# Rotated queries and keys: projected with features on partitions instead of turned by TensorE

## The chip, the cores and the metric

The kernel runs on one core of one Trainium2 chip. The metric is the device time of one execution in microseconds. Three timed runs of the kernel before gave 696.12, 699.95 and 700.84 us, a median of 699.95 us. The profiled execution, from which all durations below are taken, took 699.4 us.

## The reference, cut to what matters

One decoder layer on 512 tokens of width 1024, everything in float32. The part that the change touches is the combined input projection and the rotation of queries and keys:

```python
proj = einsum('bsd,de->bse', h, w_in)          # 1024 -> 4168 columns
q_a, k_a, v_a, q_i, k_i, w_i, q_r, k_r, v_r, g_r = split(proj, ...)
def _rope(x, positions):                       # d = 64 (a, i), d = 128 (r)
    freqs = 10000 ** (-arange(d/2) / (d/2)); ang = positions * freqs
    x1, x2 = x[..., :d/2], x[..., d/2:]
    return concatenate([x1*cos - x2*sin, x2*cos + x1*sin])
```

q_a, k_a (8 heads of 64), q_i (8 indexer heads of 64), k_i (one shared indexer key of 64), q_r and k_r (4 heads of 128) are rotated. k_i travels with w_i, eight weights per query. Then the indexer scores pick 128 keys per query, group A attends over them, group B is a retention with 4 heads, and both are projected back. A mixture of 32 experts follows.

## The kernel before, in words

All instructions stand in an order written out by hand. `Plan` (from L154) makes a list of steps; each engine walks the same list and takes from it what is its own. A step list entry `("unit", kind, block)` is one projection unit of 8 matmuls over the 8 slices of the contraction. Its kinds come in the order qi, kw, ka, qa, va, qr, kr, vr, gr (kw is the indexer key with the weights w_i). Between two units stand pieces of other work: two indexer scores (`idx`, from unit ka 0 to va 3), two attention heads (`att`, `pt`, `pv`, from va 0 on), and retention (`ret`, from gr 0 on). The attention scores of the first heads stand after unit va 0, the retention's after unit gr 0.

**A unit before.** For all kinds but kw, a unit is a block of 128 tokens: the stationary operand is 128 tokens of hT (the normed input with features on partitions), the moving operand 512 columns of the weight chunk (L763). qi has no block 0, since the first 128 queries keep all of their keys. kw is one unit with the weights stationary and 512 tokens moving (L755).

**Rotation before.** The result lies with tokens on partitions. VectorE multiplies it by cosine and by sine into one pair of buffers (L1505), GpSimd adds and subtracts the halves (L2015, L2016), then TensorE turns the 128 x 512 result with four transposes (`turn`, L783), after the next unit, and ScalarE copies it out (`bring`, L1217) to qaT, kaT, qiT, qrT, krT. For kw, ScalarE copies the unit out (L1241), TensorE turns it to tokens on partitions inside unit ka 0 (L772), VectorE rotates it (L1517), GpSimd combines, and TensorE turns it again after unit ka 0.

**What sets the order around it.** Units take the PSUM banks 0 and 1 in turn; a unit waits until VectorE's multiplications have read the unit two before it (`take`, `read_out`). Cosine and sine come from `angles()` (L1454): VectorE runs it after the last read of the turned input (L1487) and ahead of the first rotation, on 128 x 256 tables; ScalarE applies the sine (L1226, L1227) and then issues four small loads (L1228 to L1231). VectorE has in each step after the rotation its share of the adaLN sums (`ada`, L1447: 2 or 3 instructions of 128 x 512 beside the blocks of a kind) and, in the kinds qa and va, four rounds of the key selection (L1530, L1531). SP issues the weights: four chunks of 2 MB lie in a ring, and the load of chunk n waits until chunk n - 4 is used up. So two chunks, 4 MB, start when unit kw is done, and again when unit ka 3 is, when qa 3 is, and so on. The retention's decay table is loaded early (L647) into the second half of `xs`.

The expert part (from L1019) streams 96 MB of weights through seven slots.

Of the kernel before, what the change touches and what calls it, by code (L numbers as in the profile page):

```python
# [21 lines left out]
P = 128  # L22
# [66 lines left out]
ROPE = {"kw": DH, "qi": DH, "qa": DH, "ka": DH, "qr": RDH, "kr": RDH}  # L89
# [4 lines left out]
def first_block(kind):  # L94

    return 1 if kind == "qi" else 0
# [7 lines left out]
PROJECTED = [(kind, b) for kind in KINDS for b in range(first_block(kind), last_block(kind) + 1)]  # L104
# [8 lines left out]
C_ID, C_CAUSAL, C_LT, C_ONES, C_FREQ, C_IOTA = 0, 128, 256, 384, 512, 576  # L113
# [9 lines left out]
def shape_constants():  # L123
# [7 lines left out]
    c[:, C_FREQ:C_FREQ + 64] = np.float32(10000.0) ** (-np.arange(64, dtype=np.float32) / np.float32(64))  # L131
# [22 lines left out]
class Plan:  # L154


    def __init__(self):
# [24 lines left out]
        waiting = None  # L182
# [6 lines left out]
        for n, (s, b) in enumerate(units):  # L189
            name = ("unit", s, b)  # L190
            if waiting == ("turn", "kw", 0):
                use(("kwback",), 7)
# [3 lines left out]
            if waiting:  # L196
                turn(waiting)
                step(*waiting)
                waiting = None
            if s in ROPE:  # L200
                self.rope[name] = len(self.rope)
                waiting = ("turn", s, b)
# [63 lines left out]
def build(nc, t, out):  # L266
# [3 lines left out]
    with ExitStack() as ctx:  # L270
# [24 lines left out]
        posi = sb("posi", NB, I32)  # L295
# [17 lines left out]
        kwT = retbuf[0:KW, 1024:1024 + S]  # L313
# [11 lines left out]
        gr = tail(3).rearrange("p (b e) -> p b e", b=NB)  # L325

# [23 lines left out]
        posf = cols(64, 4)  # L350
# [23 lines left out]
        x_ss, x_sq, x_r, x_n = sem("x_ss"), sem("x_sq"), sem("x_r"), sem("x_n")  # L374
# [4 lines left out]
        rope_ab, roped = sem("rope_ab"), sem("roped")  # L379
# [10 lines left out]
        mix_ss, mix_sq, mix_n = sem("mix_ss"), sem("mix_sq"), sem("mix_n")  # L390
        res_ready, res_ss, res_sq = sem("res_ready"), sem("res_ss"), sem("res_sq")
# [18 lines left out]
        y_ss, y_sq, o_add = sem("y_ss"), sem("y_sq"), sem("o_add")  # L410
        x2_out, y_inv, y_scaled = sem("x2_out"), sem("y_inv"), sem("y_scaled")
        y_back = [sem(f"y_back{b}") for b in range(NB)]
        y_both = [sem(f"y_both{b}") for b in range(NB)]
# [42 lines left out]
        def read_out(use):  # L456
# [6 lines left out]
            if use == ("unit", "kw", 0):  # L463
                return kw_out, 1
            if use == ("kwback",):
                return rope_ab, plan.rope[("unit", "kw", 0)] + 1
# [22 lines left out]
        def used_up(item):  # L489

            kind, what = item
            if kind == "ada":
                return ada_done, what + 1
            if kind == "in":
                return unit_done, plan.unit[("unit", what, last_block(what))] + 1
            return wout_done, NB

# [247 lines left out]
        def _(pe):  # L745
            def chunk_unit(name, b):
                n = AT[("in", name)]
                width = KW if name == "kw" else 512
                w = chunk(n, width)
                if b == first_block(name):  # L750
# [16 lines left out]
            def turn_keys_back():  # L767
# [3 lines left out]
                for b in range(NB):  # L771
                    mm = pe.transpose(o[:, b * KW:(b + 1) * KW], kwT[:, b * P:(b + 1) * P], ident[0:KW, 0:KW])  # L772
# [62 lines left out]
            def idx(b, h):  # L835
# [3 lines left out]
                pe.wait_ge(*brought(("turn", "kw", 0)))  # L839
                pe.wait_ge(*brought(("turn", "qi", b)))  # L840
# [29 lines left out]
            def att_scores(u):  # L870
# [4 lines left out]
                pe.wait_ge(*brought(("turn", "qa", b)))  # L875
# [120 lines left out]
            for s in steps:  # L996
                if s[0] == "unit":
                    chunk_unit(*s[1:])
                elif s[0] == "turn":
                    turn(*s[1:])  # L1000
# [186 lines left out]
        def _(act):  # L1187
            a = nc.scalar
            act.dma_start(cc, t["c"].rearrange("a (p k) -> (a p) k", k=KD)).then_inc(c_in, 16)
            act.dma_start(posi[:, :], t["positions"].rearrange("a (b p) -> (a p) b", p=P),  # L1190
                          allow_slow_non_contiguous=True).then_inc(c_in, 16)
# [3 lines left out]
            act.wait_ge(c_in, 32)  # L1195
# [9 lines left out]
            a.activation(r1, ss1, ACT.Sqrt, bias=eps, scale=1.0 / D).then_inc(x_sq, 1)  # L1205
# [19 lines left out]
            act.wait_ge(ang_ready, 1)  # L1225
            a.activation(sinT[:, :], sinT[:, :], ACT.Sin).then_inc(trig_ready, 1)  # L1226
            a.activation(cosT[:, :], cosT[:, :], ACT.Sin).then_inc(trig_ready, 1)  # L1227
# [902 lines left out]
```

## Time and profile before

| what | value |
|---|---|
| median of three runs | 699.95 us |
| the profiled execution | 699.4 us |
| its span, first to last instruction | 697.6 us |
| TensorE (PE) busy | 640.6 us, 92% |
| VectorE (DVE) busy | 368.7 us, 53% |
| ScalarE (ACT) busy | 177.2 us, 25% |
| GpSimd (POOL) busy | 79.3 us, 11% |
| chain that ended last, share of PE | 82% |

The span is what the engines took; 1.8 us of the execution lie outside it. The projection stretch lasts from 41 to 345 us. In the profile the names PEld and SPq, ACTq, POOLq stand for TensorE's weight loads and for the instructions with which an engine issues a transfer. A float32 matmul is two records of the profile, so a unit has 16.

### The profile page before, as it was taken

What the parts mean: (1) busy time and instruction counts of PE and PEld (TensorE: products, weight loads), DVE (VectorE), ACT (ScalarE), POOL (GpSimd) and SP (SyncE); (2) the same over time, 40 slices, a digit from 0 to 9 for tenths busy, and PEclk for the clock granted to TensorE, in tenths of its full rate; (3) what the DMA queues carried; (4) which work ended last, traced back from release to release, by engine and by line L of the source; (5) the groups of instructions that cost most, each with busy time, mean ns of one, the idle gap of its engine ahead of it and who ended that gap; (6) DMA issues with size and microseconds to landing.
All of it is one profiled execution on the core that took longest, in us unless ns stands there. A gap on an engine that the chain in (4) does not pass through costs nothing.

```text
span 697.6 us, 7155 instructions
## 1 busy us (share of the span) xinstructions
PE 640.6 (92%) x2464; PEld 303.7 (44%) x2464; DVE 368.7 (53%) x733; ACT 177.2 (25%) x360; POOL 79.3 (11%) x96
## 2 busy tenths in 40 slices
PE   1599999999999999999979999989999999998883
PEld 1364444444344444455644457433434453333331
DVE  4864366998776764416883335872232423242055
ACT  1430111134233443541121223112221212121023
POOL 1012121210011111000000000111211121110101
PEclk9999999999999999999989997999999999998997
DMA  9994706060704225070098219799999999999996
GB/s 319 394 384 150 245 7 235 2 239 1 241 1 149 94 62 181 1 249 31 25 385 343 91 60 351 277 366 394 419 419 420 420 419 418 420 417 413 409 410 143
DMA packets 53139, 174.45 MB, mean 250 GB/s; under 512 B 10224, under 2 KB 10224, under 8 KB 42224
## 3 DMA queue, kind: packets, MB, share of 16 engines
q1 hardware_dynamic: 45136, 160.29, 59.6%
q0 software_dynamic: 6160, 12.10, 5.4%
q10 hardware_dynamic: 1808, 1.61, 0.7%
q8 instruction: 20, 0.33, 0.2%
q14 instruction: 15, 0.12, 0.0%
HBM read 168.20 MB, written 15.21 MB: 263 GB/s over the span
## 4 chain that ended last, share of the span: by engine, by line
PE 82%; DVE 6%; DMA 5%; issue 3%; ACT 2%; SPq 1%; DVEq 0%; ACTq 0%; POOLq 0%
PE psum L763 31%; PE psum L1053 14%; PE psum L1114 8%; PE psum L919 7%; DMA both_bufs<-pair_rows 3%; DVE work L1447 2%; PE psum L1026 2%; PE psum L876 2%; PE psum L896 2%; PE psum L884 2%; PE psum L841 2%; PE psum L833 1%; PE psum L850 1%; PE psum L783 1%; PE psum L904 1%
## 5 line engine op out<-in xcount | busy, mean ns | idle before, releaser
L763 PE MATMUL psum<-ring,hT 128*128 128x512 f32 x496 | 221.2, 599 | 0.0
L763 PEld LDWEIGHTS psum<-ring,hT 128*128 128x128 f32 x496 | 92.6, 191 | 115.9 <-issue 115.5
L1053 PE MATMUL psum<-ring,hT 128*64 128x512 f32 (+2 forms) x320 | 92.2, 594 | 2.2 <-DMA ring<-in_w_up_exp 1.8
L1879 DVE TENSOR_SCALAR work<-work 128x256 f32<-128x256 f32 x16 | 4.7, 291 | 101.6 <-PE psum L1063 75.8
L1053 PEld LDWEIGHTS psum<-ring,hT 128*64 128x64 f32 (+2 forms) x320 | 31.7, 142 | 49.2 <-issue 46.3
L1447 DVE SCALAR_TENSOR_TENSOR rows<-ring,sm,rows 128x512 f32<-128x512 f32 x64 | 51.0, 797 | 1.7
L1335 ACT ACTIVATE work<-psum 128x256 f32<-128x256 f32 x17 | 6.5, 384 | 146.8 <-PE psum L1053 146.8
L1114 PE MATMUL psum<-ring,work 128*64 128x512 f32 (+1 forms) x160 | 40.1, 598 | 0.7 <-ACT work L1341 0.7
L2015 POOL TENSOR_TENSOR both_bufs<-both_bufs 128x256 f32<-128x256 f32 (+1 forms) x21 | 17.0, 809 | 175.7 <-DVE both_bufs L1505 145.1
L1053 PE MATMUL psum<-both_bufs,hT 128*64 128x512 f32 x64 | 31.0, 641 | 3.3 <-issue 3.3
L2062 POOL DMA_INDIRECT pair_rows<-work,pid_t x16 | 16.0, 1000 | 153.2 <-DVE work L1891 153.2
L1505 DVE TENSOR_TENSOR both_bufs<-psum,cosT 128x512 f32<-128x512 f32 x19 | 13.1, 692 | 37.8 <-PE psum L763 28.6
L919 PE MATMUL psum<-ring,hT 128*128 128x512 f32 x64 | 30.8, 629 | 0.7 <-ACT hT L1217 0.7
L1053 PE MATMUL psum<-xs,hT 128*64 128x512 f32 x64 | 31.0, 641 | 0.0
L1217 ACT ACTIVATE work<-psum 128x512 f32<-128x512 f32 x20 | 11.4, 592 | 72.8 <-PE psum L783 71.8
L1776 DVE CUSTOM_DVE_ANT_0 xs<-psum,score 128x256 f32<-128x256 f32 (+2 forms) x24 | 12.4, 556 | 33.0 <-PE psum L876 33.0
L793 PE MATMUL psum<-cst,work 128*64 128x1 f32 x64 | 8.3, 259 | 23.3 <-DVE work L1447 23.3
L919 PE MATMUL psum<-ring,work 128*128 128x512 f32 x64 | 28.7, 593 | 0.9 <-ACT work L1289 0.9
L1891 DVE TENSOR_SCALAR work<-psum,sinT 128x512 f32<-128x512 f32 x17 | 12.8, 751 | 30.5 <-PE psum L1114 26.0
L1881 DVE RECIPROCAL work<-work 128x256 f32<-128x256 f32 x16 | 28.1, 1753 | 0.5
L1053 PE MATMUL psum<-rows,hT 128*64 128x512 f32 x64 | 28.2, 593 | 0.0
L1530 DVE MAX8 sm<-score 128x8 f32<-128x256 f32 (+2 forms) x48 | 26.7, 556 | 1.2
(310 smaller groups left out, 881.7 us busy)
## 6 DMA issues: line engine op xcount, KB each, us to landing
ring<-in_w_down_exp SPq DMA_DIRECT2D x20, 1024.0 KB, 18.2
ring<-in_w_in SPq DMA_DIRECT2D x8, 2048.0 KB, 9.4
ring<-in_w_ada SPq DMA_DIRECT2D x8, 2048.0 KB, 14.0
ring<-in_w_gate_exp SPq DMA_DIRECT2D x14, 1024.0 KB, 19.9
ring<-in_w_up_exp SPq DMA_DIRECT2D x14, 1024.0 KB, 22.8
ring<-in_w_ada SPq DMA_DIRECT2D x7, 1024.0 KB, 13.7
ring<-in_w_gate_exp SPq DMA_DIRECT2D x12, 512.0 KB, 15.2
ring<-in_w_up_exp SPq DMA_DIRECT2D x12, 512.0 KB, 15.7
```

The lines of the kernel that those rows point to most:

```text
L763: mm = pe.matmul(o[:, 0:width], hT3[:, k, b * P:(b + 1) * P], w[:, k, :], start=(k == 0), stop=(k == KD - 1))
L841: pe.matmul(o[:, 0:n], qiT[lo:lo + DH, h // 2, b * P:(b + 1) * P], kiT[lo:lo + DH, 0:n], start=True, stop=True).then_inc(sc_done, 1)
L876: pe.matmul(o[:, 0:n], qaT[lo:lo + DH, h // 2, b * P:(b + 1) * P], kaT[lo:lo + DH, h // 2, 0:n], start=True, stop=True).then_inc(sc_done, 1)
L884: mm = pe.transpose(o[:, j * P:(j + 1) * P], PEX[u % 2][:, j * P:(j + 1) * P], ident)
L919: mm = pe.matmul(o[:, :], mixed, w[:, k, :], start=(k == 0), stop=(k == KD - 1))
L1053: mm = pe.matmul(o[rows, :], XT[u % 2][:, k, rows], both(GU_SLOT[place])[:, k, :, :], start=(k == 0), stop=(k == KD - 1))
L1114: mm = pe.matmul(o[rows, :], HT[u % 2][:, i, rows], down_of(DOWN_SLOT[place])[:, i, n * 512:(n + 1) * 512], start=(i == 0), stop=(i == KF ...
L1447: ins = v.scalar_tensor_tensor(out=acc, in0=w[:, k, :], scalar=sc_[:, k:k + 1], in1=acc, op0=ALU.mult, op1=ALU.add)
L1530: link(v.max(top8, m))
L1881: v.reciprocal(e, e).then_inc(gu_step, 1)
L2015: g.tensor_tensor(dst[:, :, 0, :], xc[:, :, 0, :], xs_[:, :, 1, :], ALU.subtract)
L2062: g.indirect_dma_start(out=y_dram, out_offset=bass.IndirectOffsetOnAxis(ap=pid_t[:, u:u + 1], axis=0), in_=YO[u % 2], in_offset=None, boun ...
```

## The change

All six rotated kinds are now projected with the weights stationary (128 of the 512 columns) and the tokens moving, so the unit's result has features on partitions, as qaT and the others need it. qi gets four units, one for each 128 columns, of 384 tokens each; the other kinds have four units of 512 tokens. No `turn` remains.

The partner of a feature in the rotation now lies 32 (or 64) partitions away. VectorE multiplies the unit by cosine straight into its destination and by a signed sine into a buffer CROSS; ScalarE issues transfers from SBUF to SBUF that swap the partners' partitions, CROSS to SWAPPED: four of 32 partitions for qi, kw, ka and qa, two of 64 for qr and kr, 68 in all. GpSimd adds SWAPPED to the destination. CROSS and SWAPPED have two buffers each, so VectorE's rotation r waits for GpSimd's addition r - 2.

The tables are 128 x 512 for each of two head widths, so `angles()` computes four times as many elements. The positions arrive as a broadcast row of 256 KB instead of 2 KB. The tables lie where the decay table was; it is loaded after the chunk for gr, once all rotations are done. The indexer scores now wait for `rotated("kw")`, the attention scores for `rotated("qa")`, all four units of it, where they waited for their own block.

```diff
 def chunk_unit(name, b):
...
-                if name == "kw":
-                    for k in range(KD):
-                        mm = pe.matmul(o[0:KW, :], w[:, k, :], hT3[:, k, :], start=(k == 0), stop=(k == KD - 1))
-                    mm.then_inc(unit_done, 1)
-                    return
+                at = tokens(name)
                 for k in range(KD):
-                    if (name, b) == ("ka", 0) and k == KD // 4:
-                        turn_keys_back()
                     if (name, b) == PROJECTED[0]:
                         pe.wait_ge(*read_out(("x", k)))
-                    mm = pe.matmul(o[:, 0:width], hT3[:, k, b * P:(b + 1) * P], w[:, k, :], start=(k == 0),
-                                   stop=(k == KD - 1))
+                    if (name, b) == ("ka", 0) and k == KD // 4:
+                        turn_weights_back()
+                    if name == "kw":
+                        mm = pe.matmul(o[0:KW, :], w[:, k, :], hT3[:, k, :], start=(k == 0), stop=(k == KD - 1))
+                    elif name in TURNED:
+                        mm = pe.matmul(o[:, at], w[:, k, b * P:(b + 1) * P], hT3[:, k, at], start=(k == 0),
+                                       stop=(k == KD - 1))
+                    else:
+                        mm = pe.matmul(o[:, :], hT3[:, k, b * P:(b + 1) * P], w[:, k, :], start=(k == 0),
+                                       stop=(k == KD - 1))
                 mm.then_inc(unit_done, 1)
...
-            def turn(name, b):
-
-                use = ("turn", name, b)
-                r = plan.rope[("unit", name, b)]
-                o = take(pe, use)
-                pe.wait_ge(roped, r + 1)
-                src = ropebuf[:, 1024 + (r % 2) * 512:1536 + (r % 2) * 512]
-                for c in range(4):
-                    mm = pe.transpose(o[:, c * P:(c + 1) * P], src[:, c * P:(c + 1) * P], ident)
-                mm.then_inc(tp_done, 1)
...
-                pe.wait_ge(*brought(("turn", "kw", 0)))
-                pe.wait_ge(*brought(("turn", "qi", b)))
+                pe.wait_ge(*rotated("kw"))
...
-                    pe.wait_ge(*brought(("turn", "kr", NB - 1)))
+                    pe.wait_ge(*rotated("kr"))
...
-                pe.wait_ge(*brought(("turn", "qa", b)))
+                pe.wait_ge(*rotated("qa"))
... ScalarE
-            act.dma_start(posi[:, :], t["positions"].rearrange("a (b p) -> (a p) b", p=P),
-                          allow_slow_non_contiguous=True).then_inc(c_in, 16)
+            act.dma_start(posi, prow(t["positions"], S)).then_inc(pos_in, 16)
...
-            act.wait_ge(c_in, 32)
+            act.wait_ge(c_in, 16)
...
+            def swap(s):
+
+                kind = s[1]
+                r, at = plan.rope[s], tokens(kind)
+                act.wait_ge(rope_ab, r + 1)
+                if r >= 2:
+                    act.wait_ge(roped, r - 1)
+                rows = pieces(kind)
+                for n, here in enumerate(rows):
+                    there = rows[(n ^ 1) % 2] if kind == "kw" else rows[n ^ 1]
+                    act.dma_start(SWAPPED[r % 2][here, at], CROSS[r % 2][there, at]).then_inc(swapped[r % 2], 16)
+
...
-                    a.activation(kwT, bank(s)[0:KW, :], ACT.Copy).then_inc(kw_out, 1)
+                    a.activation(head_wts, bank(s)[DH:KW, :], ACT.Copy).then_inc(kw_out, 1)
...
-                elif s[0] == "turn":
-                    name, b = s[1:]
-                    if name == "kw":
-                        bring(s, kiT)
-                    else:
-                        bring(s, into[name][:, :, b * P:(b + 1) * P])
+                elif s[0] == "sums" and s[1] in TURNED:
+                    swap(("unit",) + s[1:])
... VectorE, angles()
+                dve.wait_ge(pos_in, 16)
+                link(v.tensor_copy(posf, posi))
+                for n in range(2):
+                    cos, sin = trig[:, n, 0, :], trig[:, n, 1, :]
+                    link(v.tensor_scalar(sin, posf, cst[:, C_TRIG + 2 * n:C_TRIG + 2 * n + 1], None, ALU.mult))
+                    link(v.tensor_scalar(turns, sin, 1.0 / (2 * math.pi), MAGIC, ALU.mult, ALU.add))
+                    link(v.tensor_scalar(turns, turns, MAGIC, None, ALU.subtract))
+                    for part in TWO_PI:
+                        link(v.scalar_tensor_tensor(out=sin, in0=turns, scalar=-part, in1=sin, op0=ALU.mult, op1=ALU.add))
+                    link(v.tensor_scalar(sin, sin, 3.1415925, -3.1415925, ALU.min, ALU.max))
+                    link(v.scalar_tensor_tensor(out=cos, in0=sin, scalar=-1.0, in1=sin, op0=ALU.mult, op1=ALU.min))
+                    v.tensor_scalar(cos, cos, math.pi / 2, None, ALU.add).then_inc(ang_ready, 1)
... VectorE, rotate(s)
+                dve.wait_ge(trig_ready, 2 * table + 2)
+                if r >= 2:
+                    dve.wait_ge(roped, r - 1)
+                if kind == "kw":
+                    dve.wait_ge(kw_out, 1)
...
+                o = bank(s)[rows, at]
+                v.tensor_tensor(dst[rows, at], o, trig[rows, table, 0, at], ALU.mult)
+                if kind == "kw":
+                    v.tensor_tensor(dst[DH:2 * DH, :], o, trig[rows, table, 0, :], ALU.mult)
+                v.tensor_tensor(CROSS[r % 2][rows, at], o, trig[rows, table, 1, at], ALU.mult).then_inc(rope_ab, 1)
... GpSimd, rotate(s)
+                pool.wait_ge(rope_ab, r + 1)
+                pool.wait_ge(swapped[r % 2], swaps_to(r))
+                g.tensor_tensor(dst, dst, SWAPPED[r % 2][:, at], ALU.add).then_inc(roped, 1)
... SP
-                if (kind, what) == ("in", "ka"):
-                    sp.wait_ge(x_n, NB)
+                if (kind, what) == ("in", "gr"):
+                    sp.wait_ge(rope_ab, len(plan.rope))
                     sp.dma_start(xs[:, 2048:4096], t["decay"]).then_inc(decay_in, 16)
```

The rest of the diff renames semaphores and moves constants.

## Rows read from the trace of the kernel before

**Rows 1.** Busy time by stretch: length, each engine's busy (instructions), granted clock, DMA share, GB/s.

```profile
420.00:690.00 270.00, 252.63 (x1103) 109.44 (x1102) 109.76 (x237) 58.63 (x114) 38.49 (x38) 0.96 0.98 390
```

**Rows 2.** Groups by line, TensorE, up to 370 us: the turns.

```profile
L783 PE MATMUL psum<-cst,both_bufs 128*128 128x128 f32 x80 | 12.0, 273 | 0.0
```

**Rows 3.** Timeline of TensorE, qi units and kw: start, length, instruction.

```profile
41.01 13.90 PE L763 MATMUL psum<-ring,hT 128*128 128x512 f32 x32
54.74 0.60 PE L783 MATMUL psum<-cst,both_bufs 128*128 128x128 f32 x4
55.18 7.03 PE L763 MATMUL psum<-ring,hT 128*128 128x512 f32 x16
...
62.48 4.03 PE L755 MATMUL psum<-hT,ring 128*72 128x512 f32 x9
```

**Rows 4.** Groups by line and shape: matmuls of 384 columns.

```profile
L850 PE MATMUL psum<-ring 128*128 128x384 f32 x8 | 3.2, 486 | 0.0
```

**Rows 5.** Timeline of VectorE up to the first rotation.

```profile
28.32 0.49 DVE L1445 TENSOR_SCALAR work<-ring,sm 128x512 f32<-128x512 f32 x1 [1.00 <-DMA ring<-in_w_ada]
...
32.38 3.12 DVE L1447 SCALAR_TENSOR_TENSOR work<-ring,sm,work 128x512 f32<-128x512 f32 x4 [0.48 <-DMA ring<-in_w_ada]
...
39.31 2.96 DVE L1487 TENSOR_SCALAR hT<-psum,sm 128x512 f32<-128x512 f32 x4 [0.65 <-PE psum L813]
```

**Rows 6.** Chain that ended last, its first piece: start, length.

```profile
1.18 7.31 DMA posi<-in_positions
```

**Rows 7.** Timeline: cost of a late MOD 2 and MOD 3 and the unit behind each.

```profile
104.05 1.96 PE L833 MATMUL psum<-rows,cst 128*128 128x512 f32 x4 [0.56 <-ACT both_bufs L1257]
105.84 7.03 PE L763 MATMUL psum<-ring,hT 128*128 128x512 f32 x16
...
180.15 2.62 PE L833 MATMUL psum<-rows,cst 128*128 128x512 f32 x4 [1.42 <-DVE sm L1776]
182.57 8.11 PE L763 MATMUL psum<-ring,hT 128*128 128x512 f32 x16
```

**Rows 8.** Busy by stretch again: the granted clock at 182 us.

```profile
182.00:183.00 1.00, 1.00 (x2) 0.39 (x2) 0.93 (x4) 0.03 (x1) 0.00 (x0) 0.50 1.04 403
```

**Rows 9.** Timeline of unit kw's end to the first indexer scores, several engines.

```profile
69.55 0.59 ACT L1241 ACTIVATE both_bufs<-psum 72x512 f32<-72x512 f32 x1 [6.27 <-PE psum L755]
...
78.30 0.79 PE L841 MATMUL psum<-work 64*128 64x256 f32 x4 [0.73 <-issue]
...
79.21 0.72 POOL L2016 TENSOR_TENSOR both_bufs<-both_bufs 128x256 f32<-128x256 f32 x1
```

**Rows 10.** Timeline of ScalarE: one of its DMA issues.

```profile
47.16 0.45 ACTq L1230 DMA_DIRECT2D rb<-in_b_group  x1
```

**Rows 11.** DMA issues: what, issuer, KB, us to landing (at 107.6, 187.9, 321, 46.3 us).

```profile
rows<-in_b_ada POOLq DMA_DIRECT2D x1, 4.0 KB, 5.2
rows<-in_b_ada POOLq DMA_DIRECT2D x1, 4.0 KB, 3.4
work<-in_g_post_ffn ACTq DMA_DIRECT2D x1, 512.0 KB, 3.7
rows<-in_g_post_mix ACTq DMA_DIRECT2D x1, 512.0 KB, 7.3
```

**Rows 12.** Timeline of the qa units to the first attention scores, several engines.

```profile
112.91 0.69 DVE L1505 TENSOR_TENSOR both_bufs<-psum,cosT 128x512 f32<-128x512 f32 x1 [4.50 <-PE psum L763]
...
134.20 2.67 DVE L1447 SCALAR_TENSOR_TENSOR rows<-ring,sm,rows 128x512 f32<-128x512 f32 x3
...
137.94 0.54 SPq L640 DMA_DIRECT2D ring<-in_w_in  x1
...
140.71 0.69 DVE L1505 TENSOR_TENSOR both_bufs<-psum,cosT 128x512 f32<-128x512 f32 x1
...
148.43 0.97 PE L876 MATMUL psum<-work 64*128 64x128 f32 x4 [0.68 <-ACT both_bufs L1257]
...
160.26 2.32 DVE L1447 SCALAR_TENSOR_TENSOR rows<-ring,sm,rows 128x512 f32<-128x512 f32 x3
```

More of the change, by code:

```diff
@@ L88 @@
 KW = DH + HEADS
-ROPE = {"kw": DH, "qi": DH, "qa": DH, "ka": DH, "qr": RDH, "kr": RDH}
 KINDS = ["qi", "kw", "ka", "qa", "va", "qr", "kr", "vr", "gr"]
-def first_block(kind):
-    return 1 if kind == "qi" else 0
+TURNED = ("qi", "kw", "ka", "qa", "qr", "kr")
 def last_block(kind):
     return 0 if kind == "kw" else NB - 1
-PROJECTED = [(kind, b) for kind in KINDS for b in range(first_block(kind), last_block(kind) + 1)]
+PROJECTED = [(kind, b) for kind in KINDS for b in range(last_block(kind) + 1)]
 ITEMS = ([("ada", 0), ("ada", 1), ("ada", 2), ("ada", 3), ("in", "qi"), ("in", "kw"), ("ada", 4), ("in", "ka"),
@@ L190, in __init__ @@
             name = ("unit", s, b)
-            if waiting == ("turn", "kw", 0):
+            if (s, b) == ("ka", 0):
                 use(("kwback",), 7)
@@ L312, in build @@
         kiT = work[:, 8192:8704]
-        kwT = retbuf[0:KW, 1024:1024 + S]
+        head_wts = retbuf[DH:KW, 0:S]
+        into = {"qi": qiT, "ka": kaT, "qa": qaT}
+        trig = xs[:, 2048:4096].rearrange("p (n f t) -> p n f t", n=2, f=2)
+        posi = ropebuf[:, 0:S].bitcast(I32)
+        posf, turns = xs[:, 0:S], xs[:, S:2 * S]
+        CROSS = [ropebuf[:, i * S:(i + 1) * S] for i in range(2)]
+        SWAPPED = [ropebuf[:, (2 + i) * S:(3 + i) * S] for i in range(2)]
         decay = xs[:, 2048:4096].rearrange("p (h t) -> p h t", h=RHEADS)
@@ L325, in build @@
         gr = tail(3).rearrange("p (b e) -> p b e", b=NB)
+        into.update(qr=qrT, kr=krT)
         def chunk(n, cols=512):
@@ L496, in used_up, with rotated, pieces, swaps_to @@
             return wout_done, NB
+        def rotated(kind):
+            return roped, plan.rope[("unit", kind, last_block(kind))] + 1
+        def pieces(kind):
+            half = (RDH if kind in ("qr", "kr") else DH) // 2
+            return [slice(at, at + half) for at in range(0, P, half)]
+        def swaps_to(r):
+            return sum(16 * len(pieces(u[1])) for u, n in plan.rope.items() if n <= r and n % 2 == r % 2)
+        def tokens(kind):
+            return slice(P if kind == "qi" else 0, S)
         def brought(use):
@@ L1506, in rotate @@
[L1506 to L1519 removed]
+                kind, g = s[1:]
@@ new lines, in rotate @@
+                r, at = plan.rope[s], tokens(kind)
+                table = 1 if kind in ("qr", "kr") else 0
+                rows = slice(0, DH if kind == "kw" else P)
+                dst = kiT if kind == "kw" else into[kind][:, g, :]
+                dve.wait_ge(unit_done, plan.unit[s] + 1)
+                dve.wait_ge(trig_ready, 2 * table + 2)
[3 more added lines that the diff above has]
+                    dve.wait_ge(kw_out, 1)
@@ new lines, in rotate @@
+                if (kind, g) == ("ka", 0):
+                    dve.wait_ge(kw_turned, 1)
+                    back = bank(("kwback",))[:, 0:NB * HEADS].rearrange("p (b h) -> p b h", b=NB)
+                    link(v.tensor_scalar(wi, back, IDX_SCALE, None, ALU.mult))
+                o = bank(s)[rows, at]
+                v.tensor_tensor(dst[rows, at], o, trig[rows, table, 0, at], ALU.mult)
+                if kind == "kw":
+                    v.tensor_tensor(dst[DH:2 * DH, :], o, trig[rows, table, 0, :], ALU.mult)
@@ L1786, in _ @@
                     kind, b = s[1:]
-                    piece = b - first_block(kind)
-                    if kind != "kw" and piece < NB - 1:
-                        ada(ADA_BESIDE[kind], piece, NB - 1)
+                    if kind != "kw" and b < NB - 1:
+                        ada(ADA_BESIDE[kind], b, NB - 1)
                 elif s[0] == "keys":
@@ L1997, in rotate @@
             def rotate(s):
[L1998 to L2017 removed]
+                kind, b = s[1:]
+                r, at = plan.rope[s], tokens(kind)
+                dst = (kiT if kind == "kw" else into[kind][:, b, :])[:, at]
+                pool.wait_ge(rope_ab, r + 1)
+                pool.wait_ge(swapped[r % 2], swaps_to(r))
+                g.tensor_tensor(dst, dst, SWAPPED[r % 2][:, at], ALU.add).then_inc(roped, 1)
             def bias(m):
@@ L2021, in bias @@
                 pool.dma_start(accB[0:1, :], b_ada[m:m + 1, :]).then_inc(bias_in, 16)
-            turns = [("turn",) + s[1:] for s in plan.rope]
             g.memset(accB, 0.0).then_inc(accB_clear, 1)
```

138 lines of the change are left out of this document (35 added, 103 removed).

## The prediction

> **What bounds the kernel now.** I read the page's busy shares first, then the groups of TensorE by line, then the timeline of each engine around the steps that the diff touches. TensorE runs without gaps through the projection stretch, so each microsecond taken off its queue there moves the rest, unless a new wait takes it back. The experts' stretch runs on its transfers [rows 1]: their share is 0.98 and the rate 390 GB/s. Its loads start when slots of the projection are used up, so what happens before it shifts it as a whole and is kept.
>
> **What goes.** There are 80 transposes, four for each of 20 turns [rows 2]. A unit is 16 records: 32 of them take 54.74 - 41.01 = 13.73 us, 0.429 each, 6.86 a unit. From one unit to the next with a turn between are 62.48 - 55.18 = 7.30 us [rows 3]. A turn is thus 0.44 us of TensorE's queue (the 0.60 of its row overlaps the unit behind), and 20 are **8.8 us**. The copies of ScalarE that go lay beside TensorE and save nothing more. qi's four units of 384 columns replace three of 512: from 128 to 384 columns the mean grows from 273 to 486 ns [rows 2, 4], 107 ns for each 128, so a record of 384 takes 0.322, a unit 5.15, and four as much as three before.
>
> I follow four points and give each as a shift against the trace of before. The turns are counted at the points: two ahead of unit kw, two between it and the first indexer scores, three in ka, five from there to the first attention scores, eight in qr and kr.
>
> **The head.** The positions' load ends the chain's first piece [rows 6], and VectorE no longer waits for it. But VectorE later stands idle for weights anyway [rows 5], so an earlier start gains nothing. The load is 256 KB, 0.7 us at the rate of [rows 1], against many tiny pieces now: I take +0.3, ends 0 and 0.7.
>
> **The tables.** VectorE's last piece of hT ends at 42.3. Then `angles()` runs ahead of any rotation: one conversion (0.5, as a TENSOR_SCALAR of this size, 0.49), and per table five of that kind at 0.52 with the link and four SCALAR_TENSOR_TENSOR at 3.12 / 4 = 0.78 [rows 5], which is 5.7, so 11.4 for both: 54.2. Rotation qi 0 adds two products of 384 columns, about 1.1 (a 512 one is 0.69 [rows 12]): 55.3. TensorE has only two banks: it ends qi 1 at 41.0 + 2 x 5.15 = 51.3 and stands 4.0 us. With two more units kw starts at 65.6 instead of 62.48 [rows 3]: **+3.1**, the two turns included. Before, the wait was covered: the tables were a quarter of the size. ScalarE's sines of the first table lie beside the second. Behind it, ScalarE issues its four loads ahead of the first swap; that delays swap qi 0, which rotation qi 2 needs, to about 62, and kw's bank only at 65.6.
>
> **The clock.** After a wait of 1.42 us with little work ahead of it, TensorE's granted clock fell to 0.50 of 2.4 GHz, 1.2 GHz [rows 8], and the MOD and the unit behind took 2.62 + 8.11 instead of 1.96 + 7.03 [rows 7]: 1.7 us. The wait of 0.56 cost nothing. A wait of 4.0 is well past both: **+1.7**; the ends are 0 and 3.4.
>
> **Unit kw to the indexer scores.** The new path, from kw's end at 69.5: ScalarE's copy 0.6 [rows 9], three products of VectorE 1.9, then four issues of ScalarE at 0.47 apiece [rows 10], the last begun at 73.5, its landing, and GpSimd's 128 x 512, twice 0.72 [rows 9], 1.4. No transfer from SBUF to SBUF is in the trace. The nearest rows: 512 KB on ScalarE's queue land in 3.7 when it is quiet [rows 11], less 1.1 for the bytes is 2.6. But two chunks, 4 MB, start when kw ends. A 4 KB load took 5.2 under such a burst and 3.4 outside [rows 11], +1.8; four small ones share it, so I take 4.6. The scores start at 79.5 instead of 78.30 [rows 9]: **+1.2**, turns included; TensorE stands 2.9 us, so the clock costs **+1.7** again. Ends: a quiet landing gives 77.5, -0.8 and no clock loss; a swap that waits for the whole burst (4.19 MB at 390 GB/s, 10.7 us, from about 72) gives 84.2, +5.9. I stay near the 5.2 row, as that is a small transfer issued into a burst. The 7.3 of the 512 KB load in a burst [rows 11] says the same for its size.
>
> The Trainium skill, DMA: Bandwidth & Descriptors, section Queues, rings and completion order, says that each DMA engine goes round the queues packet by packet. By that alone a swap would hardly notice the burst: the quiet ends, one of the rivals below. The 5.2 and 7.3 speak against "hardly".
>
> **ka.** Three turns less: **-1.3**. The swaps have two unit periods, 16 us, and need about 9.
>
> **qa to the attention scores.** VectorE sets the pace here: from rotation qa 0 at 112.91 to qa 3 at 140.71 it has no gap [rows 12], while TensorE's unit qa 3 is done before 137.94, when SP issues the next chunk. One part gets lighter. GpSimd's additions lie over the adaLN sums now, which take 2.67 against 2.32 later without GpSimd [rows 12]; in the new order they come some 6 us later, over the key selection. With about 0.3 from the indexer sums I take 0.65 for each of three units, 1.9 (ends 0 and 1.9). Rotation qa 3 then ends at 140.1, the last issue begins at 141.5, lands at 146.1 in the next burst, and GpSimd is done at 147.6 against 148.43 [rows 12]: **-0.8**. TensorE would be there at 148.43 - 0.68 - 5 x 0.44 = 145.5, so it waits 2 us; about an even chance for the clock, a bit more: **+1.0**. All five turns are lost to this wait. Ends: quiet, 145.5, so -2.4 at most; behind the whole burst, without the 1.9, +3.
>
> [...]
>
> **qr and kr.** Eight turns: **-3.5**. Two swaps a unit lie in ScalarE's wait for VectorE; `kr` has four units of vr before it is read, and the decay table as much.
>
> **The sum.** 3.1 + 0.3 + 1.7 + 1.2 + 1.7 - 1.3 - 0.8 + 1.0 - 3.5 = +3.4. Against the profiled execution's 699.4 that is 702.8; that execution stands 0.55 under the median of 699.95, so I say **703**.
>
> **The rivals.** A change under 1% can hardly be told from none here.
> - *Quiet swaps.* Kw -2.0 and no clock loss, qa -1.6 and none: 703 - 6.3, about 697. For it: 64 KB are small. Against: the 5.2. 22%.
> - *Swaps wait for the bursts.* Both critical swaps are issued 2 to 5 us after 4 MB: kw +4.7 over the forecast, qa +2.7, clock +0.7: 711, slower. It decides once a landing takes over 8 us. For it: the 512 KB load landed only as the burst before it was drained. 18%.
> - *The turns' time is won.* If the tables are done by 51 and swaps land quietly, 8.8 go and 0.3 comes: 691. Against: eleven microseconds of rows on an engine in order. 8%.
> - *A 384-column unit costs as much as one of 512*, so the change adds a unit: +6.9, of which the first stall absorbs 3.4: 706. Rows 4 speak against it. 4%.
> - The forecast: 48%.
>
> **The numbers.** The forecast alone would hold 699 to 707 (landings a microsecond either way, one clock loss more or less). The range takes the quiet ends and the burst's: 696 to 711. Faster by over 1% (under 693): the third rival and little else, 0.10. Slower by over 1% (over 707): nearly all of the second, some of the forecast with both clock losses at their upper ends, a little of the fourth: 0.24. Within 1%: 0.66.
>
> **What would show it.** L783 gone; TensorE idle near 51 to 55 and VectorE without a gap there; the clock at 0.5 behind it; the first indexer scores released by GpSimd, some 10 us after kw's end; landings of the swaps near 4.5 us with bursts and 2.6 without; the first attention scores released by GpSimd; the experts' stretch as long as before. Wrong it would be if the first stall is under 2 us, or a landing under a burst is under 3 or over 8.

## The result, and the profile after

The changed kernel takes **711.05 us** (median of five runs, 705.74 to 713.66) where the kernel before, in the runs beside it, takes 699.58 (five runs, 696.12 to 700.84): a ratio of 1.0173, with a 95% interval of 1.0135 to 1.0212. It is slower by 1.7%. The forecast was 703, within 1% of before, and its range ended at 711.

The profiled execution is the quickest of the five: 705.74 us, span 703.9, mean granted clock 0.973. The other four stand at 0.959 to 0.963. So its trace explains the loss up to the end of the projection and too little behind that; I come back to it. From the page:

```profile
PE 630.0 (89%) x2400; PEld 295.9 (42%) x2400; DVE 371.0 (53%) x742; ACT 167.3 (24%) x342; POOL 71.4 (10%) x75
...
PE 69%; DMA 9%; DVE 9%; SPq 4%; issue 4%; ACT 2%; ACTq 1%; POOL 1%; DVEq 0%; POOLq 0%
...
L1999 POOL TENSOR_TENSOR work<-work,both_bufs 128x512 f32<-128x512 f32 (+1 forms) x13 | 15.7, 1210 | 144.2 <-DMA both_bufs<-both_bufs 131.9
```

TensorE is busy 10.6 us less, as removing the turns should make it, and the span is 6.3 us longer. TensorE's share of the chain fell from 82% to 69%; transfers, VectorE and SPq hold what it lost. GpSimd's additions waited 131.9 us for the swaps. Most of that is mere waiting for the next unit; two of the waits are not, and they show on TensorE. Its timeline (start, duration, and in brackets the idle time before and its releaser):

```profile
42.57 10.49 PE L772 MATMUL psum<-hT,ring 128*128 128x384 f32 x32
55.58 10.59 PE L772 MATMUL psum<-hT,ring 128*128 128x384 f32 x32 [2.52 <-DVE both_bufs L1517]
66.01 7.03 PE L770 MATMUL psum<-hT,ring 128*72 128x512 f32 x16
85.85 1.32 PE L842 MATMUL psum<-work 64*128 64x256 f32 x4 [5.41 <-POOL work L1999]
87.09 9.75 PE L772 MATMUL psum<-hT,ring 128*128 128x512 f32 x16
...
163.21 0.89 PE L877 MATMUL psum<-work 64*128 64x128 f32 x4 [8.27 <-POOL work L1999]
164.03 8.83 PE L775 MATMUL psum<-ring,hT 128*128 128x512 f32 x16
...
196.55 1.95 PE L835 MATMUL psum<-rows,cst 128*128 128x512 f32 x4 [1.42 <-DVE sm L1772]
...
347.94 7.03 PE L775 MATMUL psum<-ring,hT 128*128 128x512 f32 x16
```

Three new stalls, of 2.52, 5.41 and 8.27 us, and two units of about 9 us where 7.1 is usual. Set against the same points of before:

| stretch | forecast | measured | from |
|---|---|---|---|
| to unit kw | +3.4 | +3.5 | 66.01 - 62.48 [rows 3] |
| clock behind the tables | +1.7 | 0 | two units take 10.59, the two before the stall 10.49 |
| kw to the indexer scores | +1.2 | +4.0 | 85.85 - 78.30 [rows 9], less 3.5 |
| clock behind that | +1.7 | +3.1 | 9.75 - 7.13 and 1.32 - 0.79 |
| ka | -1.3 | -1.3 | three turns |
| qa to the attention scores | -0.8 | +5.4 | 163.21 - 148.43 [rows 12], less the +9.4 at MOD 2 (113.43 - 104.05 [rows 7]) |
| clock behind that | +1.0 | +1.7 | 8.83 - 7.13 |
| MOD 3 | 0 | -1.7 | the loss of [rows 7] did not recur |
| qr and kr | -3.5 | -3.6 | eight turns; the shift behind MOD 3 is +14.7 |
| sum, at the last unit gr | +3.4 | +11.1 | the trace: 347.94, and 336.90 before, is +11.0 |

So +11.0 stands when the projection ends, close to the 11.5 between the medians. In this execution 4.7 us are given back later, where it fares better with the clock than the profile of before (one unit of the output projection takes 7.13 against 9.21). The profile of the ninth experiment, whose median is 710.46, keeps 8.81 there and ends at 709.68.

**The first new wait.** SP's, ScalarE's and GpSimd's instructions between kw and the scores, from three timelines:

```profile
73.07 0.54 SPq L651 DMA_DIRECT2D ring<-in_w_in  x1
73.65 0.67 SPq L647 DMA_DIRECT2D ring<-in_w_ada  x1
73.07 0.59 ACT L1252 ACTIVATE both_bufs<-psum 8x512 f32<-8x512 f32 x1 [17.11 <-PE psum L770]
75.90 2.52 ACTq L1243 DMA_DIRECT2D both_bufs<-both_bufs  x4
84.44 1.26 POOL L1999 TENSOR_TENSOR work<-work,both_bufs 128x512 f32<-128x512 f32 x1 [6.92 <-DMA both_bufs<-both_bufs]
```

The end of kw starts two chunk loads (4 MB) at 73.1 and the chain of kw. The four transfers of its swap, 64 KB each, are issued from 75.90 on; the last issue begins about 77.8, and the addition starts 6.6 us later. I call this time, from the last issue to the addition, the landing.

**The second new wait** has two parts. The chain of waits of this stretch (start, duration, what):

```profile
115.42 6.59 DMA both_bufs<-both_bufs
...
122.14 1.21 POOL work L1999
123.36 5.23 DMA rows<-in_b_ada
...
129.50 1.77 DVE rows L1454
...
154.02 0.51 ACTq L1243
...
155.21 0.61 ACTq L1243
155.85 5.75 DMA both_bufs<-both_bufs
161.73 1.34 POOL work L1999
```

GpSimd issues the load of `b_ada`, the bias of the adaLN sums, in order behind its addition for ka 3. The addition waits for a swap that lands under a burst at 122.0, so the load is issued at 123.36, and VectorE stands for it:

```profile
123.36 0.55 POOL L2003 DMA_DIRECT2D rows<-in_b_ada  x1
128.71 2.55 DVE L1454 SCALAR_TENSOR_TENSOR rows<-ring,sm,rows 128x512 f32<-128x512 f32 x2 [3.99 <-DMA rows<-in_b_ada]
137.73 2.33 DVE L1454 SCALAR_TENSOR_TENSOR rows<-ring,sm,rows 128x512 f32<-128x512 f32 x3
152.70 0.69 DVE L1514 TENSOR_TENSOR work<-psum,xs 128x512 f32<-128x512 f32 x1
```

From there VectorE has no gap up to rotation qa 3 at 152.70, so all 3.99 us arrive at the scores. Then comes the second swap under a burst: 5.75 us in the chain, a landing of 5.9.

### The profile page after: what moved, and what is told of

It reads as the page before. It is cut to its first block, busy times and chain, and to the rows that moved or that the text cites. A ratio compares the mean times of both kernels' runs of the same rounds, so it can differ in the third digit from the quotient of the medians.

```text
span 703.9 us, 7083 instructions
## 1 busy us (share of the span) xinstructions
PE 630.0 (89%) x2400; PEld 295.9 (42%) x2400; DVE 371.0 (53%) x742; ACT 167.3 (24%) x342; POOL 71.4 (10%) x75
## 4 chain that ended last, share of the span: by engine, by line
PE 69%; DMA 9%; DVE 9%; SPq 4%; issue 4%; ACT 2%; ACTq 1%; POOL 1%; DVEq 0%; POOLq 0%
PE psum L1052 14%; PE psum L772 13%; PE psum L775 11%; PE psum L1113 8%; PE psum L920 7%; DMA both_bufs<-pair_rows 3%; DMA both_bufs<-both_bufs 3%; DMA ring<-in_w_ada 2%; SPq L647 2%; PE psum L1025 2%; PE psum L877 2%; PE psum L897 2%; PE psum L885 1%; SPq L554 1%; PE psum L851 1%
## 5 line engine op out<-in xcount | busy, mean ns | idle before, releaser
L772 PE MATMUL psum<-hT,ring 128*128 128x512 f32 (+1 forms) x320 | 137.8, 585 | 2.5 <-DVE both_bufs L1517 2.5
L1052 PE MATMUL psum<-ring,hT 128*64 128x512 f32 (+2 forms) x320 | 94.0, 618 | 3.7 <-DMA ring<-in_w_up_exp 2.5
L772 PEld LDWEIGHTS psum<-hT,ring 128*128 128x128 f32 x320 | 60.5, 193 | 73.2 <-issue 60.9
L775 PE MATMUL psum<-ring,hT 128*128 128x512 f32 x192 | 86.9, 606 | 0.0
L775 PEld LDWEIGHTS psum<-ring,hT 128*128 128x128 f32 x192 | 36.3, 194 | 45.7 <-issue 45.4
L1454 DVE SCALAR_TENSOR_TENSOR rows<-ring,sm,rows 128x512 f32<-128x512 f32 x64 | 49.3, 771 | 9.2 <-DMA rows<-in_b_ada 7.5
L1052 PE MATMUL psum<-both_bufs,hT 128*64 128x512 f32 x64 | 28.2, 594 | 3.7 <-issue 3.7
L1999 POOL TENSOR_TENSOR work<-work,both_bufs 128x512 f32<-128x512 f32 (+1 forms) x13 | 15.7, 1210 | 144.2 <-DMA both_bufs<-both_bufs 131.9
L920 PE MATMUL psum<-ring,hT 128*128 128x512 f32 x64 | 28.7, 594 | 0.7 <-ACT hT L1215 0.7
L1052 PE MATMUL psum<-xs,hT 128*64 128x512 f32 x64 | 28.2, 594 | 0.0
L1264 ACT ACTIVATE both_bufs<-psum 128x256 f32<-128x256 f32 (+2 forms) x24 | 10.5, 488 | 70.4 <-PE psum L842 62.4
## 6 DMA issues: line engine op xcount, KB each, us to landing
ring<-in_w_in SPq DMA_DIRECT2D x8, 2048.0 KB, 10.7
```

Of the source, the lines that this page charges most:

```text
L772: mm = pe.matmul(o[:, at], w[:, k, b * P:(b + 1) * P], hT3[:, k, at], start=(k == 0), stop=(k == KD - 1))
L775: mm = pe.matmul(o[:, :], hT3[:, k, b * P:(b + 1) * P], w[:, k, :], start=(k == 0), stop=(k == KD - 1))
L920: mm = pe.matmul(o[:, :], mixed, w[:, k, :], start=(k == 0), stop=(k == KD - 1))
L1052: mm = pe.matmul(o[rows, :], XT[u % 2][:, k, rows], both(GU_SLOT[place])[:, k, :, :], start=(k == 0), stop=(k == KD - 1))
L1454: ins = v.scalar_tensor_tensor(out=acc, in0=w[:, k, :], scalar=sc_[:, k:k + 1], in1=acc, op0=ALU.mult, op1=ALU.add)
L1999: g.tensor_tensor(dst, dst, SWAPPED[r % 2][:, at], ALU.add).then_inc(roped, 1)
```

## The experiments

Each time stands with its ratio to the kernel before, run beside it on the same chip, and the 95% interval of the ratio; the changed kernel's is 1.0173 [1.0135, 1.0212]. One per cent is 7 us. Gains are differences of ratios, so each is uncertain by 3 to 5 us.

**1. The attention scores wait for their own block** of qa, not for all four.

```diff
-                pe.wait_ge(*rotated("qa"))
+                pe.wait_ge(roped, plan.rope[("unit", "qa", h // 2)] + 1)
```

> The changed kernel, but the attention scores of heads 2c and 2c+1 wait for the rotation of qa's unit c alone, which is all that they read, instead of all four units. If the wait for the last swap was what held TensorE (8.3 us, and 1.7 us of a lower clock behind it), this gives about 10 us. If VectorE, which was late by itself when the scores began (it reached the first softmax product only 2.2 us before they came), then sets the pace up to MOD 3, only about 5 us come back and the wait moves to MOD 3. If the swaps are not the cause at all, nothing.

Measured: 705.86 us (10 runs), ratio 1.0090 [1.0059, 1.0122]: some 5 to 6 us back.

```profile
159.91 1.28 PE L877 MATMUL psum<-work 64*128 64x128 f32 x4 [3.05 <-ACT both_bufs L1264]
161.12 9.43 PE L775 MATMUL psum<-ring,hT 128*128 128x512 f32 x16
```

The wait is 3.05 instead of 8.27, and its releaser is no longer GpSimd. It is ScalarE's copy of an indexer score's PSUM bank. That copy (159.27) stands in ScalarE's order behind the four issues of swap qa 3 (156.29 to 158.73), and these wait for VectorE's rotation: the pace that `b_ada` delays (VectorE stands 4.39 us for it here). The strict wait was a real part, but not all of it, and a clock loss remains.

**2. The bias load ahead of the addition.** GpSimd issues `bias(3)` before it waits for the swap of ka 3 (and `bias(5)` before that of kr 3).

```diff
+                if s in (("unit", "ka", NB - 1), ("unit", "kr", NB - 1)):
+                    bias(3 if s[1] == "ka" else 5)
...
-                if s[0] == "MOD" and s[1] < 5:
-                    bias(s[1] + 1)
+                if s == ("MOD", 3):
+                    bias(4)
```

> The changed kernel, but GpSimd issues the loads of b_ada for the sums behind ka and kr before the addition of the last unit of ka and kr instead of behind it. Theory: the addition waits for its swap, so the load behind it on GpSimd's queue came late, VectorE stood 4.0 us for it, and all of that reached the attention scores: 4 us come back. Rival: the scores wait for the swap's landing under the burst of weights anyway, and VectorE's 4 us are hidden: 0 to 1 us.

Measured: 705.55 us (5 runs), ratio 1.0109 [1.0070, 1.0147].

```profile
159.29 0.91 PE L877 MATMUL psum<-work 64*128 64x128 f32 x4 [4.20 <-POOL work L1999]
```

The wait falls from 8.27 to 4.20, about what VectorE had stood. Counted from MOD 2, swap qa 3 is issued 4.9 us earlier, and its landing takes 6.7 us instead of 5.9. This names the step that the forecast lacked.

**3. kw ahead of qi**, so that its swaps have four units of cover.

```diff
-KINDS = ["qi", "kw", "ka", "qa", "va", "qr", "kr", "vr", "gr"]
+KINDS = ["kw", "qi", "ka", "qa", "va", "qr", "kr", "vr", "gr"]
```

The chunks are loaded in that order too, and the indexer scores wait for their own block of qi.

> The changed kernel with unit kw and its chunk ahead of the qi units, and the indexer scores waiting for their own qi unit. Theory: the path from kw's end to the indexer scores (copy, products, swap under the burst, addition) is what made TensorE stand 5.4 us, and 2.6 us of the slower clock followed: about 8 us come back. Rival: the wait only moves to the last qi unit, or VectorE's pace in qa takes the gain: 0 to 3 us.

Measured: 705.29 us (5 runs), ratio 1.0117 [1.0071, 1.0162].

```profile
59.97 19.16 PE L772 MATMUL psum<-hT,ring 128*128 128x384 f32 x52 [4.32 <-DVE both_bufs L1517]
158.85 0.89 PE L877 MATMUL psum<-work 64*128 64x128 f32 x4 [8.23 <-POOL work L1999]
```

No wait stands before the indexer scores any more, but only about 4 of the 8.5 us of wait and clock come back. The stall for the tables grew from 2.52 to 4.32, and the wait before the attention scores is untouched. Its own part works; the stall that it lengthens takes 1.8 us. The clock is lost behind that stall too, which the profile of the changed kernel was spared. The row gives the stretch, its length and TensorE's busy time, the granted clock, the DMA share and GB/s:

```profile
61.00:62.00 1.00, 1.00 (x3) 0.50 0.87 314
```

The clock stands at 0.50 from 61 to 63 us and comes back before 64, about 3.4 us at half the clock in all: another 1.7 us. The ratio's interval overlaps that of the changed kernel, so the gain by itself is not clear of noise.

**4. The bursts held back.** SP waits with the loads of the chunks qa and qr until the critical rotation before them (kw, qa) is combined. Nothing else is changed: the swaps, the bias and the waits are as they were.

```diff
+                    if (kind, what) in (("in", "qa"), ("in", "qr")):
+                        sp.wait_ge(*rotated({"qa": "kw", "qr": "qa"}[what]))
```

> The changed kernel, but SP issues the 4 MB behind kw only when kw is rotated, and the 4 MB behind qa only when qa is; nothing else changes. Theory: the bursts make the two critical swaps land late, 6.6 and 5.8 us after the last issue: without them about 2.6, which gives 4 us at kw with some of the 2.6 us of clock, and 3 us at qa, 7 to 10 us in all. Rival: the swaps cost this by themselves: the landings stay and nothing is gained.

Measured: 699.33 us (10 runs), ratio **1.0029** [1.0005, 1.0053]: about 10 us, the largest effect of a single edit. From its timelines:

```profile
76.68 2.44 ACTq L1245 DMA_DIRECT2D both_bufs<-both_bufs  x4
80.65 1.26 POOL L2001 TENSOR_TENSOR work<-work,both_bufs 128x512 f32<-128x512 f32 x1 [3.14 <-DMA both_bufs<-both_bufs]
82.00 0.54 SPq L653 DMA_DIRECT2D ring<-in_w_in  x1
82.06 0.79 PE L844 MATMUL psum<-work 64*128 64x256 f32 x4 [0.84 <-POOL work L2001]
152.71 0.88 PE L879 MATMUL psum<-work 64*128 64x128 f32 x4 [4.70 <-POOL work L2001]
```

The last issue begins at 78.5 and the addition starts at 80.65: the same swap takes **2.1 us** when nothing else moves, 6.6 under the burst. The wait of 5.41 is 0.84, and no clock is lost behind it (the unit takes 7.13). The loads start at 82.0 instead of 73.1, and no later wait for a chunk takes the gain back. The second wait is 4.70, as VectorE still stands 4.1 for the bias; its swap too lands in 2.1 (the last issue begins at 149.2, the addition at 151.30).

**5. The turns, priced.** The kernel before, with every turn's four transposes done twice.

```diff
-                for c in range(4):
+                for c in (0, 1, 2, 3, 0, 1, 2, 3):
```

> The kernel before, with each of the 20 turns done twice into the same bank (160 transposes instead of 80). Theory: TensorE's queue sets the pace and a turn costs it 0.44 us, so this adds 8.8 us, ratio 1.0125, which is also what removing them could give at most. Rival: part of each turn lies in waits that are there anyway (for VectorE, for the scores), and it adds under 5 us.

Measured: 705.52 us (8 runs), ratio 1.0098 [1.0064, 1.0133]: +6.8 us, interval 4.5 to 9.3.

```profile
55.10 7.03 PE L763 MATMUL psum<-ring,hT 128*128 128x512 f32 x16
...
62.84 7.03 PE L755 MATMUL psum<-hT,ring 128*72 128x512 f32 x16
```

From one unit to the next are now 7.74 us, 0.44 more than in [rows 3]. The forecast's 0.44 a turn stands, and its 8.8 us lie inside the interval.

**6. Experiments 1, 2 and 3 together.**

> The changed kernel with the edits of e1, e2 and e3 together (own unit of qa, bias load first, unit kw first). Theory: the three waits are separate, so their gains add, up to VectorE's pace in qa and va: only the late tables (4 us), one clock loss and the later start (1.5 us) stand against 8.8 us of turns: 697 against before's 699.5 or so, ratio 0.995 to 1.0. Rival: VectorE sets the pace from qa to MOD 3, so that e1 and e2 overlap, and the ratio stays above 1.003.

Measured: 694.29 us (10 runs), ratio 0.9961 [0.9929, 0.9992]. The three gained 5.8, 4.5 and 3.9 us alone, 14.2, and gain 14.8 together: they add, as far as gains this uncertain can tell.

```profile
151.31 0.97 PE L877 MATMUL psum<-work 64*128 64x128 f32 x4 [0.68 <-ACT both_bufs L1264]
```

The wait before the attention scores is the 0.68 that the kernel before has in [rows 12]; the stall for the tables, 4.54, is what is left.

**7. All of that, and the tables apart.** The second table (for heads of 128, which qr needs first) is computed behind rotation qi 3, and the positions are loaded behind the input.

```diff
-            act.dma_start(posi, prow(t["positions"], S)).then_inc(pos_in, 16)
... behind the loads of the input
+            act.dma_start(posi, prow(t["positions"], S)).then_inc(pos_in, 16)
...
-            angles()
+            angles(0)
...
+                    if (kind, b) == ("qi", NB - 1):
+                        angles(1)
```

> e6, with the second table computed only after rotation qi 3 and the positions loaded only after x has landed. Theory: the first table is ready when unit two is done, so the stall of 4.3 us and its clock loss go, and the 256 KB no longer push the weights back (1.5 us): 5 to 7 us less than e6, ratio 0.985 to 0.992. Rival: the second table now delays VectorE in ka and nothing is won.

Measured: 689.32 us (4 runs), ratio 0.9888 [0.9833, 0.9942]. The stall for the tables is 0.70.

**8. The same with the order of before and the loads held** (experiments 1, 2, 4 and the two edits of 7).

> The changed kernel in its own order of units (kw behind qi), with e1, e2, the held loads of e4, and the two edits of e7. Theory: with the held loads the path behind kw leaves under 1 us, so this is as fast as e7 within 2 us. Rival: the held weights come late for qa or qr and it is over 3 us slower than e7.

Measured: **688.17 us** (4 runs), ratio **0.9870** [0.9809, 0.9931]. It beats both kernels; from experiment 7 it can't be told apart.

```profile
40.90 20.81 PE L775 MATMUL psum<-hT,ring 128*128 128x384 f32 x64
...
76.81 0.79 PE L845 MATMUL psum<-work 64*128 64x256 f32 x4 [0.84 <-POOL work L2008]
143.46 0.97 PE L880 MATMUL psum<-work 64*128 64x128 f32 x4 [0.68 <-ACT both_bufs L1270]
249.94 1.96 PE L838 MATMUL psum<-rows,cst 128*128 128x512 f32 x4 [0.74 <-DVE sm L1779]
```

The four units of qi run without a gap, and both waits are short. At MOD 4 it stands 9.9 us ahead of the kernel before (259.84 there). Of that, 1.7 is the clock loss of [rows 7] that this profile lacks; 8.2 is nearly the price of the 19 turns ahead of that point, 8.4. This is the time that the change was able to win.

**9. The positions late, alone.**

> The changed kernel, but ScalarE issues the 256 KB load of the positions only once x has landed. Theory: the broadcast row delays x (which landed at 29.1 us instead of 27.0) and through it the first unit (42.6 instead of 41.0): x lands at 27 again, the first unit starts at 41.0 to 41.6, and 1.0 to 1.6 us come back. Rival: x's landing varies by that much from run to run, and the first unit starts near 42.6 still.

Measured: 710.46 us (4 runs), ratio 1.0192 [1.0142, 1.0241]: no gain in the time. The trace has ScalarE's first square of the input at 27.19 instead of 29.07, the first unit at 42.04 instead of 42.57, and later the clock loss of 1.7 behind the tables that the profile of the changed kernel was spared. Over all profiles the first square begins at 28.16 to 29.07 with the broadcast ahead of the input and at 26.77 to 27.19 without. What the early broadcast costs the head is seen; that it costs the end anything is not.

**10. The waits filled.** Six and nine idle matmuls of 128 x 512 ahead of the two waits, into a bank that nobody reads.

> The changed kernel with TensorE kept at work in the two long waits: 6 float32 matmuls of 128 x 512 into a free bank ahead of the wait for kw, 9 ahead of the wait for qa. They compute nothing that is read. Theory: the units behind the waits were slow since the granted clock had fallen to half: they take 7.1 us again instead of 9.75 and 8.8, and the time falls by 3 to 4 us, while the waits stay as they are. Rival: the units are slow for another reason, or the filling takes longer than the waits: nothing, or slower.

Measured: 706.37 us (4 runs), ratio 1.0161 [1.0096, 1.0225].

```profile
82.20 5.31 PE L910 MATMUL psum<-cst 128*128 128x512 f32 x12
87.93 0.77 PE L845 MATMUL psum<-work 64*128 64x256 f32 x4 [0.41 <-POOL work L2004]
88.63 7.13 PE L773 MATMUL psum<-hT,ring 128*128 128x512 f32 x16
...
155.51 7.99 PE L910 MATMUL psum<-cst 128*128 128x512 f32 x18 [1.64 <-ACT both_bufs L1269]
159.86 1.27 POOL L2004 TENSOR_TENSOR work<-work,both_bufs 128x512 f32<-128x512 f32 x1 [7.61 <-DMA both_bufs<-both_bufs]
```

The unit behind takes 7.13, not 9.75, and the one behind the attention scores (163.85) 7.13, not 8.83: that the long units come from idleness is shown, by adding activity and nothing else. The second filling is too long, though: it ends at 163.5, while GpSimd's addition is done at 161.1, so it takes back 2.3 of the 4.8 us. In the time the gain of 3 to 4 us is not shown. The ratio moved by 0.0012, which two such intervals can't tell from nothing or from the expected 0.005. The same profile lost 1.7 behind the tables, where nothing was filled.

**11. The tables apart, alone.**

> The changed kernel with the second table computed behind rotation qi 3 and its sines behind the swap of kw. Theory: the stall ahead of qi 2 (2.5 us) and, in the runs in which it falls, the loss of clock there (1.7 us in three of four profiles) go: 2.5 to 4 us come back. Rival: the second table now stands in the way of kw's products or of ka's, and the wait for the indexer scores grows by as much: nothing.

Measured: 706.93 us (4 runs), ratio 1.0115 [1.0054, 1.0177]: about 4 us, though the interval overlaps that of the changed kernel.

```profile
83.90 1.32 PE L843 MATMUL psum<-work 64*128 64x256 f32 x4 [5.65 <-POOL work L2006]
```

Unit kw starts at 63.82 instead of 66.01, so the stall of 2.5 is gone, and with it the clock loss that several profiles have behind it. The next wait is as long as before: no wait behind it absorbs the gain.

## Why the prediction was wrong

**Right, and shown:** the price of a turn (experiment 5); the four units of 384 columns, two of which take 10.5 us; that the tables stall TensorE and that kw's swap and the attention scores release it late; the sum at unit kw; ka, qr and kr; GpSimd's additions no longer beside the adaLN sums of qa 1 and qa 2 (three sums take 2.33 against 2.67 in [rows 12]); the experts' stretch.

Beside qa 0 it came otherwise: GpSimd's addition (129.45 to 130.7) lay over one of the delayed adaLN sums, which took 1.77 us (129.50 in the chain above) where its neighbour took 0.76. The Trainium skill, SBUF — State Buffer, section SBUF: two separate sides, says that a VectorE instruction with two SBUF inputs and a GpSimd instruction that reads SBUF shut each other out for a whole instruction. The trace agrees: the sum reads two tensors of SBUF and took 1.0 us more beside an addition of 1.25.

**The step that failed most: "qa to the attention scores",** -0.8 forecast, +5.4 measured. It had VectorE set the pace from rotation qa 0 to qa 3, which held, but followed only VectorE's own instructions. It did not ask what GpSimd's queue holds behind an addition that now waits for a transfer. It holds the bias load, and VectorE stood 3.99 us for it. Experiment 2 moves this load (and its fellow behind kr) and nothing else. Of the other 2.2, 1.3 are the landing (5.9 for 4.6), 0.4 the issues, and 0.5 VectorE's: the 1.0 of the sum beside the addition, less some 0.5 that its other work was lighter than forecast.

**The term mis-sized: the landing under a burst in "Unit kw to the indexer scores".** Forecast 4.6, measured 6.6; and ScalarE's issues, 2.52 for four, came out at 0.61 apiece behind the first where I took 0.47. Of the 2.8 us that the step was off, the landing is 2.0, the issues 0.4, and ScalarE's copy and VectorE's products with the gaps between them 0.4 (2.9 from kw's end to the first issue, for 2.5). The 4.6 was put together from a quiet landing of 2.6 and 1.8 more for the burst. The quiet part was too long (2.1, experiment 4) and the burst's much too short (4.5). The 1.8 was the difference of two 4 KB loads in [rows 11], and one of them was misread. The load at 187.9 us that took 3.4 was not outside a burst. In the profile of before (length; PE, PEld, DVE, ACT and POOL busy; granted clock, DMA share, GB/s):

```profile
186.00:188.00 2.00, 2.00 (x6) 0.82 (x5) 1.70 (x3) 0.00 (x0) 0.14 (x1) 1.00 1.04 393
```

It was issued into the end of one, so the difference says little of what a burst costs. The 512 KB load of 7.3 us was the better neighbour.

The Trainium skill, DMA: Bandwidth & Descriptors, section Queues, rings and completion order, says that the DMA engines go round their queues packet by packet. By that alone a swap would have landed nearly as fast under the burst, and the first wait would have been near the 0.84 of experiment 4. The traces do not bear this out: 2.1 quiet, 6.6 and 5.9 with 4 MB on SP's queue. The same page, section Anatomy of one DMA — SWDGE (gpsimd) path, puts the fixed cost of a transfer on GpSimd's path at about 2.0 us. The quiet 2.1, for transfers that ScalarE issues, is close to it.

**The clock.** Behind the waits of 5.41 and 8.27 the trace lost 3.1 and 1.7 us, together 4.8 where I had 2.7; behind the 2.52 none, where I had 1.7. This last is the luck of one execution: in the profiles of experiments 1, 2, 4, 9 and 10, with the same stall at 2.15 to 2.52, the two units behind it take 12.28 instead of 10.59, which is the 1.7. Stretches of the changed kernel (length, TensorE's busy time, granted clock, DMA share, GB/s):

```profile
75.00:85.00 10.00, 5.44 (x14) 1.00 1.02 325
85.00:86.00 1.00, 0.15 (x2) 0.78 1.06 389
86.00:87.00 1.00, 1.00 (x4) 0.50 1.04 383
...
91.00:97.00 6.00, 6.00 (x14) 0.88 0.03 7
...
161.00:163.00 2.00, 0.00 (x0) 0.50 0.52 183
```

At the first wait the clock falls to 1.2 GHz as the wait ends and comes back some 5 us into the unit, so the work pays, not the idleness. The longer second wait holds part of the slow time itself: the clock is at 0.50 before it ends and comes back 3.4 us into the unit, so less is lost there.

**Two misses that cancel.** The head came out at +1.6 (first unit 42.57, 41.01 before) for +0.3, the tables' stall at 2.52 for 4.0: VectorE's tables take 10.7 us (43.77 to 54.51) where I took 11.9, its long instructions 0.71 for 0.78 and its short ones 0.46 with the link for 0.52. The sum at kw was right, its parts were not.

**The rivals.** 711 is the time of the rival in which swaps wait for the whole burst, but its mechanism is not what happened. It was to decide once a landing takes over 8 us; they take 6.6 and 5.9. The first swap has landed at 84.4, and the DMA share is still 1.06 and 1.04 up to 87 us. The second lands at 161.6, just as its burst ends (a share of 0.52 from 161 to 163), which alone would fit the rival; in experiment 2 the same swap has landed at 157.9 and the DMA share is still 1.06 after 159 us (the same columns as above, with the number of matmuls in brackets):

```profile
159.00:160.00 1.00, 0.71 (x4) 0.56 1.06 389
```

The change is slow by a landing in between, by the load behind the addition, and by the clock. "Quiet swaps" is what experiment 4 makes of it by one edit. "The turns' time is won" (691) is what experiments 7 and 8 make of it.

**Open:** what the filled waits of experiment 10 save at the end, if anything; and why executions of the same kernel lose the clock at different places.

## What to carry to other kernels

When a step is given a wait for a transfer, read on in the same queue: what stands behind it there, and who needs that. And when the end of one step starts both a burst of loads and the transfer on the critical path, hold the burst until the small transfer has landed, if the ring has slack: two waits of SP were worth 10 us here, more than the 8.8 us of the 80 transposes that the change removed.

## What the runs showed of the hardware

- A swap between partitions, four transfers of 64 KB each, lands 2.1 us after its last issue when nothing else moves (experiment 4, twice). With two 2 MB loads on SP's queue it takes 6.6 and 5.9 in the changed kernel, and 5.8 to 7.0 over the profiles of experiments 1, 2, 3, 9, 10 and 11.
- ScalarE's issues in a row of four take mostly 2.44 to 2.54 us together, 0.61 each behind the first.
- A broadcast of 256 KB issued ahead of the input delays it by 1.0 to 2.3 us (first square at 28.16 to 29.07 in eight profiles, at 26.77 to 27.19 in the five without it), where its bytes alone are 0.7 at 390 GB/s.
- After a stall of 2.15 to 2.52 us the clock was lost in five profiles (two units of qi take 12.28) and not in one (10.59). After waits of 4.2 to 8.5 us it was lost each time in the profiles of this kernel and of experiments 1 to 4, 6, 9 and 11, with a unit of 512 columns behind at 8.1 to 9.8 us instead of 7.1, and once (experiment 1) after 3.05.
- An adaLN sum of VectorE that reads two SBUF tensors takes 1.77 us beside a GpSimd addition of 1.25, and 0.76 without it.
